# Output projection, FFN norm, queries and ranking by token half, with the second half beside the first expert rows

**Profiler page.** The page is one execution under the profiler, slowest core; times in us unless marked ns, Lnnn a source line. Parts: engine busy times, 40 slices in busy tenths (PEclk is TensorE's granted clock), DMA queues, the critical chain, the costliest instruction groups (busy, mean ns, idle before and its releaser), DMA issues. The chain is left out here.

```text
span 2147.4 us, 22840 instructions
## 1 busy us (share of the span) xinstructions
PE 1808.9 (84%) x7432; PEld 1146.0 (53%) x7432; DVE 1347.4 (63%) x3105; ACT 847.5 (39%) x2341; POOL 681.9 (32%) x584
## 2 busy tenths in 40 slices
PE   7979887888787788798889788787787779799897
PEld 6968543343332232587774343343232239699896
DVE  6658857657657555594876757757746447377632
ACT  4361343343344343435224343344334337365331
POOL 4000344454454443220026444454345300000320
PEclk9999999999999999999999999999999999999998
DMA  6447799999999999544669999999999964244001
GB/s 240 144 160 274 311 423 421 421 421 421 421 421 421 421 422 421 226 158 157 253 274 377 421 421 421 421 421 421 422 421 421 422 274 154 87 165 137 21 1 49
DMA packets 107687, 660.93 MB, mean 308 GB/s; under 512 B 11952, under 2 KB 13360, under 8 KB 41648
## 3 DMA queue, kind: packets, MB, share of 16 engines
q0 software_dynamic: 73728, 536.90, 60.3%
q1 hardware_dynamic: 33840, 122.56, 15.9%
HBM read 658.37 MB, written 1.05 MB: 307 GB/s over the span
## 5 line engine op out<-in xcount | busy, mean ns | idle before, releaser
L636 PE MATMUL banks<-big 128*128 128x512 f32 x1680 | 805.5, 624 | 199.0 <-ACT big L866 198.7
L1197 DVE SCALAR_TENSOR_TENSOR big<-big 128x1024 bf16<-128x1024 f32 x420 | 509.5, 1224 | 392.4 <-DMA big<-in_experts,big 391.7
L942 POOL DMA_INDIRECT big<-in_experts,big x420 | 476.1, 1133 | 856.7 <-PE banks L636 518.4
L636 PEld LDWEIGHTS banks<-big 128*128 128x128 f32 x1680 | 314.7, 196 | 671.5 <-ACT big L866 347.3
L858 ACT ACTIVATE big<-big 128x1 f32<-128x1 f32 x512 | 101.8, 199 | 533.1 <-DVE big L1197 527.7
L866 ACT ACTIVATE big<-constants,big 128x128 f32<-128x128 f32 x512 | 205.6, 402 | 67.6 <-PE banks L636 22.4
L636 PE MATMUL banks<-expert_rows,big 128*128 128x512 f32 x368 | 175.1, 610 | 30.4 <-ACT big L866 30.4
L1197 DVE SCALAR_TENSOR_TENSOR big<-expert_rows,big 128x1024 bf16<-128x1024 f32 x92 | 111.8, 1223 | 79.2 <-DMA expert_rows<-in_experts,big 79.1
L862 ACT ACTIVATE big<-big 128x1 f32<-128x1 f32 x512 | 150.7, 294 | 17.6
L942 POOL DMA_INDIRECT expert_rows<-in_experts,big x92 | 111.1, 1208 | 127.8 <-PE banks L636 85.2
L1563 PE MATMUL banks<-x_parts,chunk_parts 128*128 128x256 f32 x1056 | 136.9, 289 | 2.9 <-DVE chunk_parts L1553 2.9
(11 more groups left out here) (375 smaller groups left out, 2254.5 us busy)
## 6 DMA issues: line engine op xcount, KB each, us to landing
big<-in_ada SPq DMA_DIRECT2D x48, 512.0 KB, 9.6
weight_ring<-in_w_in SPq DMA_DIRECT2D x40, 512.0 KB, 4.3
weight_ring<-in_gdn_in SPq DMA_DIRECT2D x32, 512.0 KB, 3.4
weight_ring<-in_w_out SPq DMA_DIRECT2D x16, 640.0 KB, 4.2
late_queries<-in_wq SPq DMA_DIRECT2D x16, 512.0 KB, 7.8
weight_ring<-in_lru_in SPq DMA_DIRECT2D x16, 512.0 KB, 4.1
big<-in_experts,big POOLq DMA_INDIRECT x420, 19.9
expert_rows<-in_wq SPq DMA_DIRECT2D x8, 512.0 KB, 6.1
```

Of the source, the lines that this page charges most:

```text
L636: last = nc.tensor.matmul(sums_e[tt][:, c * 512:(c + 1) * 512], diag[:, v % NDIAG], rows_e[v % NBUF][:, D + c * 512:D + (c + 1) * 512], st ...
L942: nc.gpsimd.indirect_dma_start(rows_e[v % NBUF], None, d_e, bass.IndirectOffsetOnAxis(ap=expert[:, h, tt, a:a + 1], axis=0)).then_inc(arri ...
L1197: nc.vector.scalar_tensor_tensor(waste[:, v % 2], rows_e[v % NBUF][:, 0:D], 1.0, x_rows[:, tt], ALU.mult, ALU.mult, accum_out=dots[:, v:v ...
```

**Starting point.**

- median of 3 runs: 2145.5 us (2144.82 to 2147.64)
- the profiled execution's own time: 2149.18 us
- its span: 2147.4 us
- TensorE matmul busy: 1808.9 us (84%)
- VectorE busy: 1347.4 us (63%)
- ScalarE busy: 847.5 us (39%)
- expert rows (queue q0): 536.90 MB, 60.3% of 16 DMA engines' span
- other loads (queue q1): 122.56 MB, 15.9%
- mean granted TensorE clock: 0.953

**Task.**

```python
x = x + cat @ w_out[l]
x = x + peer_ffn(rmsnorm(x, norm_ffn[l]), peer_wq[l], peer_subkeys[l], peer_u[l], peer_v[l])

def peer_ffn(xn, wq, subkeys, u_tab, v_tab):
    q = (xn @ wq).reshape(b, s, PEER_HEADS, 2, PEER_HALF)
    sc = jnp.einsum('bshjc,hjkc->bshjk', q, subkeys)
    top_s, top_i = lax.top_k(sc, PEER_TOPK)
    cand = top_s[..., 0, :, None] + top_s[..., 1, None, :]
    best, ci = lax.top_k(cand.reshape(b, s, PEER_HEADS, PEER_TOPK * PEER_TOPK), PEER_TOPK)
    idx = i1 * PEER_N_KEYS + i2      # i1, i2: the two picked keys of each candidate
    g = jax.nn.softmax(best, axis=-1)
    act = gelu(einsum('ckd,cd->ck', u_tab[idx], xn))
    return einsum('ck,ckd->cd', g * act, v_tab[idx])
```

**Change tried.** The eight output tiles run first for tokens 0 to 127, with norm, query of head 0, scores, ranking and decoding for that half; the first expert rows of that half are asked for then. The output tiles of tokens 128 to 255, their norm, query and scores follow on TensorE, and their ranking on VectorE behind unit 3. All eight output weight tiles stay in SBUF (four in the ring, four in dead mixer buffers). Fourteen query tiles get places of their own; two come once the second half is projected. There are 9 row buffers in place of 11, and the rows of units 4 and 8 wait for the second half's projection and sums. The queries of heads 1 to 3 move in between the first units. Eighteen of the 24 modulation tiles move ahead, to three places in the mixer stage.

```diff
@@ -80,29 +80,35 @@
 PARTED = [n for n in range(2, NIN) if n not in POSITION_MAJOR]
 POOL_LOWS = 5
 N_OUT = NPROJ
-N_WQ = N_OUT + KD
-WQ_AHEAD = (4, 5, 6, 7)
-WQ_LATE = tuple(range(8, 2 * PH))
-WQ_RING = tuple(m for m in range(2 * PH) if m not in WQ_AHEAD + WQ_LATE)
-N_RING = N_WQ + len(WQ_RING)
+N_RING = N_OUT + WSLOTS
+WQ_PARTS, WQ_OUTER = 10, 4
+WQ_LAST = WQ_PARTS + WQ_OUTER
 NCOND = 3 * KD
-ADA_SLOTS = 7
-ADA_BEFORE = 4
-ADA_AFTER = (3, 3, 3, 3, 3, 3, 2, 0)
-ADA_LATE = {N_OUT + WSLOTS + i: range(8 + 3 * i if i else ADA_SLOTS, min(NCOND, 11 + 3 * i)) for i in range(6)}
+ADA_EARLY = 14
+EARLY_SLOTS = 9
+LATE_SLOTS = 7
+ADA_CENTRED, ADA_SPREAD, ADA_GROUPED = range(0, 9), range(9, ADA_EARLY), range(ADA_EARLY, ADA_EARLY + 4)
+ADA_AFTER = (1, 1, 1, 1, 1, 1, 0, 0)
+ADA_LOADS = {10 + j: (j,) for j in range(EARLY_SLOTS)}
+ADA_LOADS.update({22: (9, 10), 23: (11, 12, 13)})
 
 
 NEXPERT = NK * NK
 UNITS = NT * SLOTS
 ROW = 2 * D
-NBUF = 11
+NBUF = 9
 NDIAG = 4
 RING = 2
-EARLY_HEADS = 4
 HEAD_UNITS = NT * TOPK
-TILE_AT = {HEAD_UNITS * (h - EARLY_HEADS) + 20 + 8 * j: 2 * h + j for h in range(EARLY_HEADS, PH) for j in range(2)}
-SCORES_AT = {HEAD_UNITS * (h - EARLY_HEADS) + 30: h for h in range(EARLY_HEADS, PH)}
-CHOICE_AT = {HEAD_UNITS * (h - 1) + 8: h for h in range(1, PH)}
+TILE_AT = {0: 2, 2: 3, 14: 4, 18: 5}
+TILE_AT.update({HEAD_UNITS * (h - 3) + 20 + 8 * j: 2 * h + j for h in range(3, PH) for j in range(2)})
+SCORES_AT = {4: 1, 22: 2}
+SCORES_AT.update({HEAD_UNITS * (h - 3) + 31: h for h in range(3, PH)})
+KEEP_LAG = 2
+SECOND_HALF_AT = 3
+RANK_AT = {8: 1, 28: 2}
+RANK_AT.update({HEAD_UNITS * (h - 2) + 14: h for h in range(3, PH)})
+CHOICE_AT = {HEAD_UNITS * (h - 1) + 14: h for h in range(1, PH)}
 DECODE_AT = {at + 4: h for at, h in CHOICE_AT.items()}
 EXP_AT = {at + 2: h for at, h in DECODE_AT.items()}
 GATES_AT = {at + 8: h for at, h in DECODE_AT.items()}
...
@@ -240,7 +250,9 @@
     expert = r(PH, NT, TOPK).bitcast(U32)
     diag = r(NDIAG, P)
     waste = r(2, D // 2).bitcast(BF16)
-    rows_e = [r(ROW) for _ in range((XN_AT - r.at) // ROW)] + mem_["rows"]
+    rows_front = [r(ROW) for _ in range((XN_AT - r.at) // ROW)]
+    sq_second = rows_front[5][:, 0:KD * P].rearrange("p (k t) -> p k t", k=KD)
+    rows_e = rows_front[0:1] + rows_front[6:9] + rows_front[1:6]
     assert len(rows_e) == NBUF
     hit = Region(work, 4 * T)(NT * 2 * TOPK, TOPK)
     out_e = [query.rearrange("p m t -> p (m t)"), x_rows[:, 0]]
@@ -268,22 +280,27 @@
     for i in range(NBUF):
         arrived(f"rows_loaded{i}")
 
-    ahead_at = {m: (NBUF - 2 + i // 2, i % 2) for i, m in enumerate(WQ_AHEAD)}
-
-    late_at = dict(zip(WQ_LATE, mem_["late"]))
 
     def query_weights(m):
 
-        if m in late_at:
-            return late_at[m]
-        if m in ahead_at:
-            buffer, half = ahead_at[m]
-            return rows_e[buffer][:, half * D:(half + 1) * D]
-        return wring[:, query_at(m) % WSLOTS, 0:D]
-
-    def query_at(m):
-
-        return N_WQ + WQ_RING.index(m)
+        if m < WQ_PARTS:
+            return mem_["late"][m]
+        if m < WQ_PARTS + WQ_OUTER:
+            i = m - WQ_PARTS
+            return mem_["rows"][i // 2][:, i % 2 * D:(i % 2 + 1) * D]
+        return wring[:, m - WQ_LAST, 0:D]
+
+    def half(v, m, tt):
+
+        return v[:, m, tt * P:(tt + 1) * P]
+
+    def out_bank(m, tt):
+
+        return nc_ps[(4, 5, 6, 7)[m % 4] if tt == 0 else (0, 1, 4, 5)[m % 4]][:, 0:P]
+
+    def gates_made(h, at):
+
+        return 1 if (h, at) == (0, (0,)) else h + 2
 
     def unit(v):
 
...
@@ -361,30 +386,34 @@
                         sp.wait_ge(s("w_used"), n - WSLOTS + 1)
                     src = w_source(l, n)
                     sp.dma_start(wring[:, n % WSLOTS, 0:src.shape[1]], src).then_inc(s(f"w_loaded{n % WSLOTS}"), 16)
-                    if n == WSLOTS:
-                        for m in WQ_AHEAD:
-                            sp.dma_start(query_weights(m), d_wq[l, m]).then_inc(s("ahead_loaded"), 16)
                     if n == 0:
                         sp.dma_start(memT, d_mem).then_inc(s("mem_loaded"), 16)
                         sp.dma_start(xc, d_xc).then_inc(s("par_loaded"), 16)
                     if n == 8:
                         sp.wait_ge(s("memn_ready"), KD)
                         sp.dma_start(cact, d_c).then_inc(s("c_loaded"), 16)
-                    if n in ADA_LATE:
-                        for j in ADA_LATE[n]:
-                            load_ada(j)
+                    for j in ADA_LOADS.get(n, ()):
+                        load_early(j)
                     if n == N_OUT + WSLOTS - 1:
-                        for m in WQ_LATE:
-                            sp.dma_start(query_weights(m), d_wq[l, m]).then_inc(s("late_loaded"), 16)
-                        for j in range(ADA_SLOTS):
+                        for m in range(WQ_LAST):
+                            sp.dma_start(query_weights(m), d_wq[l, m]).then_inc(s("query_loaded"), 16)
+                        for j in range(LATE_SLOTS):
                             if j == 3:
                                 sp.wait_ge(s("scores_ready"), 12)
                             if j == 5:
                                 sp.wait_ge(s("turned"), 12)
-                            load_ada(j)
+                            load_late(j)
+                        sp.wait_ge(s("attn_out"), 2)
+                        for m in range(WSLOTS, KD):
+                            sp.dma_start(out_late[m - WSLOTS], d_w_out[l, m]).then_inc(s("out_loaded"), 16)
+                        for i in range(LATE_SLOTS, NCOND - ADA_EARLY):
+                            load_late(i)
                         sp.wait_ge(s("sum_diff"), 1)
                         sp.dma_start(sub[:, 0:PH], d_sub[l, 0].rearrange("p (m c) -> p m c", m=PH)).then_inc(s("sub_loaded"), 16)
                         sp.dma_start(sub[:, PH:], d_sub[l, 1].rearrange("p (m c) -> p m c", m=PH)).then_inc(s("sub_loaded"), 16)
+                        sp.wait_ge(s("out_done1"), KD)
+                        for m in range(WQ_LAST, 2 * PH):
+                            sp.dma_start(query_weights(m), d_wq[l, m]).then_inc(s("last_loaded"), 16)
 
             @block.tensor
             def _(pe):
@@ -550,27 +579,34 @@
                 pe.wait_ge(s("sq_diff"), 1)
                 total(nc_ps[6][:, T:2 * T], cat_sq, None, GT * 2, GT).then_inc(s("sum_diff"), 1)
 
-                def token_sums(k):
-
-                    pe.wait_ge(s("sq_ffn"), k + 1)
-                    for tt in range(NT):
-                        last = nc.tensor.matmul(nc_ps[2 + tt][:, 511:512], sq[:, k, tt * P:(tt + 1) * P], ones[:, 0:1],
-                                                start=(k == 0), stop=(k == KD - 1))
-                    return last
+                def token_sums(k, tt):
+
+                    pe.wait_ge(s(f"sq_ffn{tt}"), k + 1)
+                    src = half(sq, k, 0) if tt == 0 else sq_second[:, k]
+                    return nc.tensor.matmul(nc_ps[2 + tt][:, 511:512], src, ones[:, 0:1], start=(k == 0), stop=(k == KD - 1))
 
                 order = [GT * g + i for g in (0, 3, 1, 4, 2) for i in range(GT)]
+
+                def out_tile(m, tt):
+
+                    if m < WSLOTS:
+                        wt = w_tile(N_OUT + m)[:, 0:WSIZE]
+                    else:
+                        pe.wait_ge(s("out_loaded"), 16 * (KD - WSLOTS))
+                        wt = out_late[m - WSLOTS]
+                    wt = wt.rearrange("p (k c) -> p k c", k=KMIX)
+                    if m >= 4:
+                        pe.wait_ge(s(f"out_added{tt}"), m - 3)
+                    for i, k in enumerate(order):
+                        if m == 0 and tt == 0 and i % GT == 0:
+                            pe.wait_ge(s("cat_ready"), i // (2 * GT) + 1)
+                        last = nc.tensor.matmul(out_bank(m, tt), wt[:, k], half(cat, k, tt), start=(i == 0), stop=(i == KMIX - 1))
+                    last.then_inc(s(f"out_done{tt}"), 1)
+
                 for m in range(KD):
-                    wt = w_tile(N_OUT + m)[:, 0:WSIZE].rearrange("p (k c) -> p k c", k=KMIX)
-                    if m >= 4:
-                        pe.wait_ge(s("out_added"), m - 3)
-                    for i, k in enumerate(order):
-                        if m == 0 and i % GT == 0:
-                            pe.wait_ge(s("cat_ready"), i // (2 * GT) + 1)
-                        last = nc.tensor.matmul(nc_ps[4 + m % 4][:, 0:T], wt[:, k], cat[:, k], start=(i == 0), stop=(i == KMIX - 1))
-                    last.then_inc(s("w_used"), 1)
+                    out_tile(m, 0)
                     if m >= 1:
-                        token_sums(m - 1)
-
+                        token_sums(m - 1, 0)
 
                 def key_scores(h):
 
...
@@ -646,24 +675,27 @@
                     last.then_inc(s("peer_turned"), 1)
 
                 first_query(0, 0)
-                token_sums(KD - 1).then_inc(s("sum_ffn"), 1)
```

(161 more changed lines are left out.)

55 lines of the change are left out of this document (30 added, 25 removed).

**Estimate beforehand.** The prediction took the kernel to be bound first by TensorE, then by DMA where the change acts; rows starting about 18 us sooner per layer, 36 us in two, with no extra loss at their start, gave 2109 us, range 2092 to 2131.

**After the run.** Run time went down by 1.3%.

The changed kernel takes 2118.92 us (median of four runs, 2117.82 to 2125.02) against 2146.57 us of the kernel before beside it: a ratio of 0.9872, 95% interval 0.985 to 0.9895. The forecast was 2109 us, 2092 to 2131. Of the 36.5 us expected (from 2145.5 us), 27.7 came.

A forecast was written before the change was run, and what follows sets the result against it.

The forecast's parts named there:

- forecast of 36 us ahead of the rows: Before each layer's expert rows: the rows start about 18 us sooner in each layer, 36 us in two.
- Projecting half the tokens takes about 22 us of TensorE in place of 38: Output tiles on TensorE: a half tile with its token sum takes some 2.7 us, eight about 22 us instead of 38.
- The modulation tiles go into waits of VectorE: VectorE keeps up with one 1.22 us modulation tile per output tile; the others move into its waits.
- The chain from the last scaled tile to the first row stays near 14.6 us: Between the last scaled output tile and the first expert row: the chain's length stays near 14.6 us.
- The fifth row waits some 10 us for the second half's projection: Early row stage: rows four and later wait some 10 us for that projection, about what four units last.
- The start of the rows loses as much as before: First units of the row stage: despite queries and second-half ranking between them, the start loses as much as the start before.
- Nine buffers do in the steady part: Steady row stage: two units less queued cut the shortest landing time from 13.7 to about 8.7 us; the queue doesn't run dry.
- The forecast's other side: In-order TensorE and VectorE hold first units, nine buffers starve the queue at rankings: 20 us lost per layer, about 2150; slower 0.08.

**Why the prediction was right, and where 8 us were given back.**

The main cause of the measured outcome is that the first expert row is asked for 16.6 us sooner in the first layer and 18.6 us sooner after the rows before it in the second, mostly because only one half of the tokens is projected ahead of it. The row stage, 1.05 MB every 2.49 us at 421 GB/s, is pulled forward as a block. Shown by undoing that alone: with both halves projected ahead of the first ranking, and all else kept, the first row is at 223.5 us in place of 204.1 and the kernel takes 2145.7 us, 0.999 of the kernel before.

The forecast of 36 us ahead of the rows met 35.2, in part by luck: of its terms one came out smaller, and another had no number. The steps:

- *Projecting half the tokens takes about 22 us of TensorE in place of 38: right in kind, too large in size.* A half tile was put at 2.7 us and measured 2.46. But from the first output instruction to the end of the last tile TensorE took 26.2 us in place of 39.8, 13.7 us less (14.3 in the second layer) and not 16: the third tile starts at 173.3 us, for 174.5 us before, since during the first two TensorE stood idle for 2.30 and 1.42 us until parts of `cat` were there.
- *The modulation tiles go into waits of VectorE: right, and worth more than nothing.* With 14 of them ahead of the attention and 4 more ahead of the output tiles, the first output instruction did not slip (161.9 us, 163.2 before). Before, VectorE scaled the last tile 3.1 us after TensorE had ended it (206.08 and 203.01 us; 4.4 us in the second layer), behind a modulation tile that waited for its weights; now it is 0.4 us (188.47 and 188.10). That gives 2.7 and 4.0 us. The forecast has no such term, yet it says 18 us where 38 - 22 leaves 16. No run moves these tiles alone.
- *The chain from the last scaled tile to the first row stays near 14.6 us: right within 1.0 us*, 15.6.
- *The fifth row waits some 10 us for the second half's projection: right.* It was asked for 9.95 us behind the first.
- *The start of the rows loses as much as before: the term that was mis-sized, at nothing.* The row stages grew by 5.3 and 2.7 us. Counted from the first row issue, the first 61 rows landed after 167.4 and 164.7 us in place of 162.3 and 162.2: 5.1 and 2.5 us, nearly all that was given back.
- *Nine buffers do in the steady part, since a shortest landing time of 13.7 us leaves 8.7: right.* The shortest landing time was 8.8 us. The other 195 rows took 491.3 and 490.6 us in place of 491.0 and 490.4. But the forecast priced the two buffers at nothing at the start as well; with eleven of them the first 61 rows came 7.0 and 2.1 us sooner.

The modulation tile that stood ahead of the last scaled tile in the kernel before, with the idle time before it and who ended it:

```profile
204.21 1.23 DVE L319 SCALAR_TENSOR_TENSOR big<-big 128x1024 f32<-128x1024 f32 x1 [0.86 <-DMA big<-in_ada]
```

What was given back is the price of nine buffers under more early work, not of the work alone. With eleven buffers and the same order, the row stages took 653.0 and 654.2 us in place of 659.9 and 656.5, 9.2 us less in all, and the kernel 2113.2 us. With nine in the old order the kernel took 2158.1 us against 2146.8, and its first 61 rows landed 4.2 and 2.5 us later. At the start, the rate fell to 297 GB/s because query tiles of TensorE, 3.62 us each, stand between the first units: without the first two of them, and ScalarE's copies of them, the kernel took 2112.0 us, with nine buffers, and the first 61 rows landed after 161.0 and 160.5 us. VectorE's ranking of the second half, the natural suspect at this place, is not the cause: in the one run without it the first 61 rows took 167.5 and 167.2 us, and VectorE only waited there, 11.70 us, for ScalarE. Nor are the two query tiles that are now loaded beside the rows: without their loads the row stages were 659.6 and 656.1 us.

Behind the start, the longest pauses of the row issues are at the rankings. In the changed kernel, one that begins at 498.85 us, and then the stretches of 5 us around it (busy time of PE, PEld, DVE, ACT and POOL, granted TensorE clock, DMA share, GB/s):

```profile
498.85 1.27 DVE L1185 MAX8 big<-big 128x8 f32<-128x128 f32 x6
...
502.30 0.94 POOL L978 DMA_INDIRECT big<-in_experts,big  x1 [2.47 <-PE banks L665]
...
509.70 12.67 PE L665 MATMUL banks<-big 128*128 128x512 f32 x23 [7.67 <-ACT big L898]
...
513.75 1.16 POOL L978 DMA_INDIRECT big<-in_experts,big  x1 [10.52 <-PE banks L665]
```

```profile
505.00:510.00 5.00, 0.30 (x1) 0.30 (x2) 4.93 (x20) 1.10 (x4) 0.00 (x0) 0.50 1.02 423
510.00:515.00 5.00, 5.00 (x7) 2.08 (x7) 4.86 (x12) 2.50 (x8) 1.16 (x1) 0.54 1.02 423
515.00:520.00 5.00, 5.00 (x12) 2.01 (x11) 4.93 (x8) 1.61 (x6) 2.42 (x3) 1.00 0.99 370
520.00:525.00 5.00, 5.00 (x18) 3.23 (x17) 3.80 (x8) 4.67 (x10) 4.05 (x3) 1.00 0.98 398
```

GpSimd asks for no row from 502.30 to 513.75 us. TensorE, idle for 7.67 us, goes on at a granted clock of 0.50 to 0.54, the lower level of 1.2 GHz; what that adds to the pause no run separates. The rate then falls to 370 and 398 GB/s, and yet no row is late. The landing times of the rows asked for at 502.30 and at 513.75 us:

```profile
DMA to landing us min/median/max: 17.7/17.7/17.7
...
DMA to landing us min/median/max: 8.8/8.8/8.8
```

They land at 520.0 and 522.5 us, 2.5 us apart, like those before and behind them. When the second was asked for, 6.2 us of earlier transfers were left, and a row asked for on an empty queue landed after 5.6 us, of which the transfer is 2.49. The Trainium skill, in "DMA: Bandwidth & Descriptors", section "Anatomy of one DMA — SWDGE (gpsimd) path", puts about 2.0 us on top of the bytes; here 5.6 - 2.49 leaves 3.1 us, counted from the start of the issue, which is more. With eleven buffers the same ranking brings the same low clock and the same pause, and the rate holds, but the rows come no faster:

```profile
500.00:510.00 10.00, 7.30 (x12) 3.25 (x13) 9.76 (x21) 3.60 (x12) 2.10 (x2) 0.63 1.01 420
510.00:520.00 10.00, 10.00 (x33) 5.76 (x32) 8.03 (x14) 6.95 (x18) 5.58 (x4) 1.00 1.02 423
```

How a rate can fall without delaying a row, the end of a stage lets one guess. In the kernel before, behind the last row issue (850.5 us), DMA share and GB/s fall like this, in stretches of 2 us:

```profile
866.00:868.00 2.00, 1.63 (x4) 0.38 (x2) 1.02 (x2) 0.82 (x3) 0.00 (x0) 1.00 0.27 102
868.00:870.00 2.00, 1.87 (x4) 0.68 (x4) 0.80 (x1) 0.08 (x1) 0.00 (x0) 1.00 0.13 53
870.00:872.00 2.00, 0.57 (x2) 0.30 (x2) 0.77 (x3) 0.90 (x3) 0.00 (x0) 1.00 0.06 25
```

From 870 us on a share of 0.06 is left, that of one of the 16 DMA engines, and the last row lands at 874.0 us. If a row lands with its slowest engine, the others can run out of work for a while, and lower the rate, at no cost. That this is what happens at the rankings is argued, not shown.

The forecast's other side, 20 us lost per layer, had one right ingredient, first units held back by engines in order; that nine buffers starve the queue at each ranking did not come about. It was far too large: 5.3 and 2.7 us.

**What to carry to other kernels.**

Where a transfer-bound stage follows a serial chain, compute only what its first transfers need, and let the rest run beside them: the stage moves as a block, here by 35 us. What then stands between its first units must be read on each in-order engine, since the holder was TensorE's 3.62 us tile and ScalarE's wait for it, not the longest job in sight. Before buffers are traded for room, take a long pause in the issues (11.5 us in the case shown) from what is in flight when it begins (17.7 us) and compare the rest with the 5.6 us that a row needs to land on an empty queue; here 6.2 us sufficed. Do so for the start of the stage on its own, where the queue is not yet full. And judge a loss by when the data land, not by the rate.

**What the runs showed of the hardware that was not expected.**

TensorE's granted clock fell to 0.50 in a stage in which TensorE is busy 86% of the time (172.19 of 200 us from 300 us on), during 7.67 us of idleness in the ranking (505 to 510 us); and at the first unit it was 0.61 and 0.53 (224 to 228 us) after 3.78 us of idleness. There the sum of one unit took 3.57 us, against 1.98 us in the steady part. The Trainium skill, in "TensorE: Matmul & The Clock Gate", section "What's actually happening", gives 1.2 GHz for the idle or cold array; the rows agree with the level.

A lower transfer rate delayed no row behind the start of a stage: the changed kernel moved 370 GB/s from 515 to 520 us, and rows landed every 2.4 to 2.5 us through it. With nine buffers or eleven, the last 195 rows of a stage took 490.0 to 491.4 us in every kernel here.

Taking 1.05 MB of loads out of the row stage shortened it by next to nothing (659.6 against 659.9 us, 656.1 against 656.5), although DMA is what bounds it: in the stretches concerned the queue was waiting for buffers.
